# Sums, spreads and the mixing of r, k and v put in other places of a two-layer hybrid trunk

## What was changed

Five places are edited.

- In `behind_norm_tiles` the sums for the second half of the tokens come after tile 0 and not after tile 1, their spread after tile 3 and not after tile 5. For the kernel's first norm (q == 0) each tile is taken in both halves at once.
- In `behind_norm_mm` (the four FFNs and the DeltaNet's input) the spread of the norm is issued inside unit 3, ahead of tile 5 of its first half, and not ahead of the unit.
- In `out_act`, for the projections with one unit a tile (`gdn_out` and `wo`), the high parts of the next product's first two units are taken at j == 2 and not at j == 3, and wait for one unit less.
- The last unit of r and of k goes tile by tile through both halves (`tiles_in_turn_mm`); after each of the first seven tiles it counts the semaphore `x_used` up.
- ScalarE's part of the mixing of k and v waits for `x_used` tile by tile; tiles 0 to 4 come ahead of the copy of the last unit's result, tiles 5 to 7 behind it.

```diff
--- before.py
+++ after.py
@@ -286,7 +286,7 @@
             act.wait_ge(raw_in[n % 4], 16 * (n // 4 + 1))
             if name == "lora" and j > 1:
                 act.wait_ge(R["lw_up"], past(R["lw_up"], j - 1))
-            free = 2 * (BASE[name] - (j < 3))
+            free = 2 * (BASE[name] - (j < 3) - (name in ("ffn1_in", "ffn3_in") and j < 2))
             if free > 0:
                 act.wait_ge(acc, free)
             dst = EARLY[name][0][j] if j < 2 else whi[n % 2]
@@ -329,7 +329,7 @@
             with pool.Fori(1, COUNT[name] // 4) as i:
                 body(4 * i, False)
 
-        def unit_mm(pe, name, u, j, out, hi, lo, k0=0, start=True, stop=True, between=None):
+        def unit_mm(pe, name, u, j, out, hi, lo, k0=0, start=True, stop=True, between=None, between_half=1):
 
             base, kt = BASE[name], KT[name]
             n = base + u + j
@@ -337,7 +337,7 @@
             pe.wait_ge(w_lo, n + 1)
             for half in range(2):
                 for k in range(kt):
-                    if between is not None and half == 1:
+                    if between is not None and half == between_half:
                         between(k)
                     wh = whi[two][:, k * P:(k + 1) * P]
                     wl = wlo[two][:, k * P:(k + 1) * P]
@@ -369,17 +369,29 @@
 
         def behind_norm_mm(pe, name, q):
             behind_norm_tiles(pe, name, q)
-            spread_norm_pe(pe, q)
-            unit_mm(pe, name, 0, 3, pair(3), xh, xl)
+
+            def between(k):
+                if k == 5:
+                    spread_norm_pe(pe, q)
+            unit_mm(pe, name, 0, 3, pair(3), xh, xl, between=between, between_half=0)
 
         def behind_norm_tiles(pe, name, q, inside=None):
 
             base = BASE[name]
             bufs = [(EARLY[name][0][j], EARLY[name][1][j]) for j in range(2)] + [(whi[base % 2], wlo[base % 2])]
+            if q == 0:
+                for k in range(NM):
+                    pe.wait_ge(x_lo, SETS[name] + k + 1)
+                    for j in range(3):
+                        if k == 0:
+                            pe.wait_ge(w_lo, base + j + 1)
+                        if j == 1:
+                            square_sum_pe(pe, q, k)
+                        first_products(pe, j, k, *bufs[j])
+                return
             for hf in range(2):
                 for k in range(NM):
-                    if q or hf == 0:
-                        pe.wait_ge(x_lo, SETS[name] + NM * hf + k + 1)
+                    pe.wait_ge(x_lo, SETS[name] + NM * hf + k + 1)
                     if hf and k == 0 and q:
                         pe.wait_ge(h_upd, UPDATES * (q // 2 - 1) + len(TILE_GROUPS[0]))
                     if hf and k == NM - 1 and inside is not None:
@@ -390,9 +402,9 @@
                         if j == 1 and hf == (q > 0):
                             square_sum_pe(pe, q, k)
                         first_products(pe, j, k, *bufs[j], halves=(hf,))
-                    if q and hf == 0 and k == 1:
+                    if q and hf == 0 and k == 0:
                         post_sums_pe(pe, q - 1, 1)
-                    if q and hf == 0 and k == 5:
+                    if q and hf == 0 and k == 3:
                         spread_post_pe(pe, q - 1, 1)
             if q:
                 pe.wait_ge(h_upd, UPDATES * (q // 2))
@@ -654,10 +666,13 @@
                     n = base + 4 * i + j
                     if not (last and j >= 2) and not (isinstance(i, int) and 4 * i + j < ahead):
                         split_hi(act, name, 4 * i, j + 2)
+                    if last and j == 2 and per_tile == 1:
+                        early_hi(act, then, 0)
+                        early_hi(act, then, 1)
                     if last and j == 3:
                         act.activation(warm[:, q // 2:q // 2 + 1], eps[:, 0:1], ACT.Sqrt)
                         if then is not None:
-                            for jj in range(3):
+                            for jj in range(2 if per_tile == 1 else 0, 3):
                                 early_hi(act, then, jj)
                     if j % per_tile == per_tile - 1:
                         mt = j // per_tile
@@ -1940,7 +1955,7 @@
             "q_in", "q_ar", "q_zero", "q_be", "q_am", "q_g_mm", "q_g", "q_v_mm", "q_b_mm", "q_wq_mm", "q_v_cp", "q_b_cp", "q_wq_cp",
             "q_n_mm", "q_n", "q_y_mm", "ys_up", "q_uvm", "q_ds_mm", "q_se", "q_add", "q_out", "g2_in", "mu_mm", "yc",
             "ysq", "var_mm", "gn_rt", "gn_rs", "gn_bc", "gn1", "gn3", "g_mm",
-            "g_cp", "bo_b", "bo_g", "yg")
+            "g_cp", "bo_b", "bo_g", "yg", "x_used")
         own = len(steps) - len(spare)
         R = dict(**{n: sem("r_" + n) for n in steps[:own]},
                             **{n: take_over(S[old], last) for n, (old, last) in zip(steps[own:], spare)})
@@ -1982,8 +1997,12 @@
                 hi, lo = (pre_hi[u], pre_lo[u]) if u < 2 else (whi[n % 2], wlo[n % 2])
                 pool.tensor_tensor(lo[:, 0:NM * P], raw[n % 4][:, 0:NM * P], hi[:, 0:NM * P].bitcast(F32), ALU.subtract).then_inc(w_lo, 1)
 
-        def mix_act(act, i):
-            for m in range(NM):
+        def mix_act(act, i, tiles=range(NM)):
+            for m in tiles:
+                if i and m < NM - 1:
+                    act.wait_ge(R["x_used"], past(R["x_used"], (NM - 1) * (i - 1) + m + 1))
+                elif i:
+                    act.wait_ge(acc, 2 * BASE["rkv"[i]])
                 act.wait_ge(R["mix"], past(R["mix"], 8 * i + m + 1))
                 act.activation(wh(xh, m), tb[m % 2][:, :, :], ACT.Copy).then_inc(x_hi, 1)
 
@@ -1991,10 +2010,8 @@
             return pair(m % (3 if i == 2 else 4))
 
         def rkv_act(act, i, name, dst):
-            if i:
-                act.wait_ge(acc, 2 * BASE[name])
-            mix_act(act, i)
             if i == 0:
+                mix_act(act, 0)
                 rkv_hi(act, 0, 2)
             rkv_hi(act, i, 3)
             if i == 0:
@@ -2008,8 +2025,12 @@
                     rkv_hi(act, i + 1, 0)
                     rkv_hi(act, i + 1, 1)
                     rkv_hi(act, i + 1, 2)
+                if m == NM - 1 and i < 2:
+                    mix_act(act, i + 1, range(5))
                 act.wait_ge(acc, 2 * (BASE[name] + max(m, 1 if i == 2 else 0) + 1))
                 act.activation(wh(dst, m), rkv_pair(i, m), ACT.Copy).then_inc(R["r_cp"], 1)
+                if m == NM - 1 and i < 2:
+                    mix_act(act, i + 1, range(5, NM))
                 if i == 2:
                     key_square_act(act, m)
 
@@ -2023,6 +2044,22 @@
         def key_sum_pe(pe, m):
             pe.wait_ge(R["kq_sq"], past(R["kq_sq"], m + 1))
             sum_rows(pe, 6, two_cols[:, 30 - 2 * m:62 - 2 * m], tb[m % 2], m == 0, m == NM - 1).then_inc(R["kq_mm"], 1)
+
+        def tiles_in_turn_mm(pe, name, u, out):
+
+            n = BASE[name] + u
+            pe.wait_ge(w_lo, n + 1)
+            for k in range(NM):
+                wh_, wl_ = (t[n % 2][:, k * P:(k + 1) * P] for t in (whi, wlo))
+                for half in range(2):
+                    o, r = out[:, half, :], 2 * k + half
+                    pe.matmul(o, wh_, xh[:, r, :], start=(k == 0), stop=False)
+                    pe.matmul(o, wh_, xl[:, r, :], start=False, stop=False)
+                    mm = pe.matmul(o, wl_, xh[:, r, :], start=False, stop=(k == NM - 1))
+                    if k == NM - 1:
+                        mm.then_inc(acc, 1)
+                if k < NM - 1:
+                    mm.then_inc(R["x_used"], 1)
 
         def rkv_pe(pe, i, name):
             if i:
@@ -2034,6 +2071,9 @@
                 free = 8 * i + m - (2 if i == 2 else 3)
                 if free > 0:
                     pe.wait_ge(R["r_cp"], past(R["r_cp"], free))
+                if m == NM - 1 and i < 2:
+                    tiles_in_turn_mm(pe, name, m, rkv_pair(i, m))
+                    continue
                 unit_mm(pe, name, m - m % 4, m % 4, rkv_pair(i, m), xh, xl)
                 if i == 2 and m > 2:
                     key_sum_pe(pe, m - 3)
```

## The computation

```python
def trunk(h, ...):
    for i in range(DEPTH):                       # DEPTH = 2
        h = h + 0.5 * rms_norm(swiglu(rms_norm(h, ng[0]), w_in, w_out), ng[1])
        u = rms_norm(h, ng[2])
        out = gdn_mixer(u, ...) if i % 2 == 0 else rwkv_mixer(u, ...)
        h = h + rms_norm(out, ng[3])
        h = h + 0.5 * rms_norm(swiglu(rms_norm(h, ng[4]), w_in, w_out), ng[5])

def rwkv_mixer(x, shift_prev, ...):
    x_prev = jnp.concatenate([shift_prev[:, None], x[:, :-1]], axis=1)
    xs = x[:, :, None] + (x_prev - x)[:, :, None] * lerp      # six mixed inputs
    rkv = jnp.einsum('btsd,sde->btse', xs[:, :, :3], w_rkv)   # r, k, v
    ...
```

## Where the time went without the edit

| what | value |
|---|---|
| median of 3 runs | 2796.61 us (2793.44 to 2798.59) |
| the profiled execution | 2801.65 us, its span 2799.4 us |
| mean granted TensorE clock | 0.969 |
| TensorE (PE) busy | 2632.7 us, 94% of the span |
| VectorE (DVE) busy | 1144.1 us, 41% |
| ScalarE (ACT) busy | 889.7 us, 32% |
| GpSimd (POOL) busy | 1013.8 us, 36% |
| DMA | 202.98 MB, mean 73 GB/s |

### Its profile

The page is one execution under the profiler, slowest core; times in us unless marked ns, Lnnn a source line. Parts: engine busy times, 40 slices in busy tenths (PEclk is TensorE's granted clock), DMA queues, the critical chain, the costliest instruction groups (busy, mean ns, idle before and its releaser), DMA issues. The chain is left out here.

```text
span 2799.4 us, 62132 instructions
## 1 busy us (share of the span) xinstructions
PE 2632.7 (94%) x27185; PEld 2545.8 (91%) x27185; DVE 1144.1 (41%) x1458; ACT 889.7 (32%) x1281; POOL 1013.8 (36%) x478
## 2 busy tenths in 40 slices
PE   9999999997989999999999999899488889999998
PEld 8999998997888899999899999899378858999998
DVE  3333127845554533321533322731755455433313
ACT  4222223233323422222422222433533333422221
POOL 2444432333434244443244443133044252344432
PEclk9999999998997999999999999999799989999999
DMA  4222222221012222222222222122000022122321
GB/s 147 86 89 91 94 72 73 90 66 38 2 53 108 69 90 85 90 101 77 68 83 90 91 101 73 53 85 80 11 3 4 4 80 77 61 90 83 104 86 53
DMA packets 55195, 202.98 MB, mean 73 GB/s; under 512 B 6384, under 2 KB 8560, under 8 KB 55024
## 3 DMA queue, kind: packets, MB, share of 16 engines
q1 hardware_dynamic: 55024, 200.38, 21.2%
HBM read 190.68 MB, written 9.67 MB: 72 GB/s over the span
## 5 line engine op out<-in xcount | busy, mean ns | idle before, releaser
L317 POOL TENSOR_TENSOR wlo<-raw,whi 128x1024 fp32r<-128x1024 f32 (+1 forms) x261 | 708.9, 2716 | 1025.3 <-ACT whi L282 1025.3
L346 PE MATMUL ps<-xh,whi 128*128 128x272 f32 x3600 | 1040.2, 289 | 4.2 <-POOL wlo L317 2.4
L348 PE MATMUL ps<-xh,wlo 128*128 128x272 f32 x3600 | 1044.0, 290 | 0.0
L347 PE MATMUL ps<-xl,whi 128*128 128x272 f32 x3600 | 1036.4, 288 | 0.0
L346 PEld LDWEIGHTS ps<-xh,whi 128*128 128x128 f32 x3600 | 679.0, 189 | 7.6 <-issue 4.9
L347 PEld LDWEIGHTS ps<-xl,whi 128*128 128x128 f32 x3600 | 680.0, 189 | 0.0
L348 PEld LDWEIGHTS ps<-xh,wlo 128*128 128x128 f32 x3600 | 678.0, 188 | 0.0
L282 ACT ACTIVATE whi<-raw 128x1024 fp32r<-128x1024 f32 (+1 forms) x261 | 297.4, 1140 | 1117.9 <-PE ps L348 1105.8
L348 PE MATMUL ps<-mh,wlo 128*128 128x272 f32 x1408 | 406.1, 288 | 0.0
L346 PE MATMUL ps<-mh,whi 128*128 128x272 f32 x1408 | 405.8, 288 | 0.0
L347 PE MATMUL ps<-ml,whi 128*128 128x272 f32 x1408 | 405.4, 288 | 0.0
(11 more groups left out here) (488 smaller groups left out, 3342.7 us busy)
## 6 DMA issues: line engine op xcount, KB each, us to landing
raw<-w SPq DMA_DIRECT2D x245, 512.0 KB, 3.5
raw<-w SPq DMA_DIRECT2D x64, 704.0 KB, 4.0
mS<-state_gdn SPq DMA_DIRECT2D x8, 512.0 KB, 5.3
gdn_s_s<-mS SPq DMA_DIRECT2D x8, 512.0 KB, 2.7
h<-xT SPq DMA_DIRECT2D x4, 544.0 KB, 9.4
yT<-h SPq DMA_DIRECT2D x8, 272.0 KB, 2.2
go_r<-w SPq DMA_DIRECT2D x4, 512.0 KB, 6.1
S<-state_rwkv SPq DMA_DIRECT2D x8, 256.0 KB, 4.1
```

The costliest lines, as they stand in the source:

```text
L317: pool.tensor_tensor(wlo[two][:, 0:kt * P], raw[slot][:, 0:kt * P], whi[two][:, 0:kt * P].bitcast(F32), ALU.subtract).then_inc(w_lo, 1)
L346: pe.matmul(o, wh, hi[:, r, :], start=(start and k == 0), stop=False)
L347: pe.matmul(o, wh, lo[:, r, :], start=False, stop=False)
L348: mm = pe.matmul(o, wl, hi[:, r, :], start=False, stop=(stop and k == kt - 1))
```

## On the chip

The edit saved 0.63% of the run time.

The changed kernel took 2780.2 us (median of 4 runs, 2774.08 to 2781.52) beside 2796.24 us for the kernel before, a ratio of 0.9937 (95% interval 0.9923 to 0.9951): 16.0 us less. In a second comparison, on another occasion, the same two took 2778.9 and 2801.1 us, a ratio of 0.9918 (0.9902 to 0.9935): 22.2 us less. The profiled executions' spans, 2799.4 and 2777.8 us, are 21.6 us apart.

A forecast was written before the change was run, and what follows sets the result against it. TensorE, busy 94% of the span, was taken as the bound, leaving its waits and half clock to win: 10.7 + 2.7 + 2.5 + 6.9 + 0.5 = 23.3 us, less 2 us, giving 2775 us, range 2766 to 2787.

The forecast's parts named there:

- Sums and spread earlier: At five handovers from output projection to next input: removes TensorE's second and third low-part waits, about 0.85 + 1.3 us each, 10.7 us.
- The norm's spread inside unit 3: Issuing the next norm's spread inside unit 3 hides TensorE's wait for the reciprocal, 2.7 us.
- High parts earlier behind the two short projections: Behind gdn_out and wo: ScalarE free 2 us sooner, removing most of the 3.0 us wait for last squares, 2.5 us.
- Mixing of k and v beside the last unit of the product before: Between r, k and v: mixing starts some 4 us before the unit ends, removing idle time and half clock, 6.9 us.
- First layer: In the first layer the new order takes out only about 0.5 us.
- The 2 us taken off for later splits of unit 5: The norm's copy comes 3 us later, so ScalarE splits unit 5's weights just when wanted, four places; 2 us lost.

## Review

### Why the prediction was right

The forecast was 2775 us with a range of 2766 to 2787 us, 21.6 us less than before; the change brought 16.0 us in the first comparison (2780.2 us) and 22.2 us in the second. The main cause is the earlier sums and the earlier spread of the second half at the five handovers between an output projection and the next input: they cut TensorE's wait for the low part of the input from 16.4 us in 15 waits to 5.5 us in 10. With these two moves alone in the kernel before the same wait fell to 5.5 us and the kernel took 7.8 us less (ratio 0.9972, interval 0.9963 to 0.9982).

- **Sums and spread earlier, 10.7 us.** Right in mechanism and in size of the waits, 10.9 us. Ahead of the lora units VectorE had waited 0.85 us for the sums and 2.47 us for the spread; after the change it waits 0 and 0.21 us. What it brings in time is less, 7.8 us. At one of the five places, lora, the clock took its part back in the traces; whether that is the whole difference is not shown.
- **The norm's spread inside unit 3, 2.7 us.** Right: that wait was 2.7 us in 4 places and is gone.
- **High parts earlier behind the two short projections, 2.5 us of the 3.0 us wait for the last squares.** This term was too large: the wait fell to 1.5 us, in five small pieces of at most 0.6 us. But the sums alone, with the high parts where they were, made that wait 3.6 us, as they are now asked for before ScalarE has the last squares; against that the high parts' share is 2.1 us.
- **Mixing of k and v beside the last unit of the product before, 6.9 us.** Half wrong. Between k and v all of the 2.1 us went. Between r and k 3.2 us of idle time and 1.6 us of clock were forecast and 0.7 us and 1.7 us came. The step that failed is "mixing (1.5 us a tile) starts some 4 us before that unit ends, and TensorE finds its tiles ready". Between k and v it started 4.5 us before the end, but between r and k only 2.4 us before it, since ScalarE had spent 4.6 us on tanh and sigmoid of the lora products. Then, beside GpSimd's subtractions for k's first units, two instructions of VectorE took 2.50 and 2.82 us and not 0.71 and 0.79 us. With tanh and sigmoid taken two units earlier mixing started 4.5 us before the end, VectorE was held for 1.2 us less, and the idle time between r and k was 0; the kernel's time, 2779.8 us, stayed that of the changed kernel. How the 2.56 us divide between the late start and the hold is open. With the whole part undone the kernel took 5.7 us more, of which the traces account for 4.4 us.
- **First layer, 0.5 us.** Right: the second wait for a low part there, 0.5 us, is gone in every trace with the edit. Idle time fell by 1.0 us between the first two traces, but the first wait differs from one execution to the next: 1.9 to 3.9 us in three traces without the edit, 3.5 to 4.3 us in five with it.
- **The 2 us taken off for later splits of unit 5.** This loss was forecast because ScalarE copies the norm's spread later and then splits unit 5's weights late. It is near in size, but in one place and not in four. At the DeltaNet's input TensorE waits 3.8 or 3.9 us for unit 5's low part in every trace with the norm's spread inside unit 3, and 2.0 us in the kernel before and with the sums alone moved: 1.8 us lost. In the FFNs nothing came: TensorE has no wait between 41 and 60 us of the changed kernel's span, where unit 5 of the first FFN lies, and its waits for weights between 898 and 1740 us, where the next two FFNs lie, are the 0.3 us that they were.
- **The clock.** Outside the stretch between r and k it was not in the forecast at all, and it is the largest unforeseen term. From lora's first matmul to r's first the changed kernel took 46.0 us at a mean clock of 0.85, the kernel before 44.0 us at 0.96: 2.0 us longer with 2.4 us less idle time, so 4.4 us of gain given back. In its second trace it took 44.5 us at 0.88, so 2.9 us. Without the 48 small matmuls there the clock stayed at 1.00 and the stretch took 38.3 us. The DeltaNet's scan, which the change doesn't touch, was 3.8 us shorter, 222.5 for 226.3 us, at a clock of 0.90 for 0.87.

So the sum came near for partly the wrong reasons. By the first two traces the waits give 17.1 us (18.9 us less the 1.8 us at the DeltaNet's input), the clock another 1.7 us between r and k, the scan is 3.8 us shorter, and lora gives 4.4 us back: 18.2 us, between the two timed gains of 16.0 and 22.2 us. That the sum fits is partly luck: the unforeseen gain in the scan nearly cancels the unforeseen loss behind lora. The remaining 3.4 us of the 21.6 us between the two profiled spans are not all accounted for; some 1.4 us of them are clock in the first 46 us (0.96 for 0.93). The two comparisons differ by 6 us because the kernel before took 4.9 us more and the changed one 1.3 us less in the second; why they did stays open.

### What to carry to other kernels

At a handover where one engine's short messages (sums, a spread row) pass through TensorE's queue in order, place them by when their inputs are ready and not by where they read well: VectorE's waits of 0.85 and 2.47 us were worth 2.2 us of TensorE's idle time at each of five places. Before work is moved forward to overlap a product, look at what each engine does in that stretch: ScalarE was busy elsewhere and began 2 us late, and an instruction of VectorE that overlaps one of GpSimd may last until 0.6 us after the other one's end. Where one helper pays, as here the spread inside unit 3 (2.7 us), look for what it delays (unit 5's weights, 1.8 us). And count the clock with the idle time: 2.4 us of waits removed ahead of a burst of small matmuls made its stretch 0.5 to 2.0 us longer.

### What the runs showed of the hardware

- **VectorE beside GpSimd.** VectorE's subtraction and multiply-add of 128x544 tiles, each with two inputs in SBUF, took 2.50, 2.82, 3.12 (between k and v) and 3.30 us when started during a subtraction of GpSimd, and 0.71 to 0.79 us otherwise. Each ended 0.6 us after the end of a subtraction, not in proportion to the overlap; those of 3.12 and 3.30 us had begun 0.2 and 0.3 us before one subtraction ended and were held through the next. The Trainium skill says in "SBUF — State Buffer", section "SBUF: two separate sides", that for a VectorE instruction with two inputs in SBUF, against a GpSimd instruction that reads SBUF, the two engines' shared ports are an exclusive lock that the one that starts first holds for its whole instruction while the other is blocked. The traces agree, with the numbers just given.
- **Full activity by the records, half clock by the grant.** In the changed kernel TensorE had no idle time from 1744.4 us on, and the clock fell at some 1767 us all the same. In the window from 1766 to 1780 us which begins inside the first burst of small matmuls (128x8 outputs, one each 0.11 us at full clock and 0.21 us at half), it is busy throughout and is granted 0.53:

```profile
1766.00:1780.00 14.00, 14.00 (x72) 13.34 (x72) 3.49 (x5) 4.44 (x7) 4.72 (x2) 0.53 0.16 61
```

  The lower level is 1.2 GHz, the upper 2.4 GHz. "TensorE: Matmul & The Clock Gate", section "Part 1: The HAM clock gate", of the Trainium skill says that the clock is set by how busy TensorE has been recently. By its records this trace doesn't agree, with 0.53 granted at 100% busy; the measurement decides. The kernel before has the same bursts, kept full clock through them in both traces and fell for 3.4 us about 1 us behind the second one. So the bursts don't bring the long fall about alone. What in the new timing does was not tried.
- **The clock's pattern repeats in places, and differs in others.** The two traces of the kernel before agree to 0.1 us in the lora stretch and in the DeltaNet part, half clock included. But the later RWKV scan took 345.5 us in one and 349.0 us in the other, and the lora stretch 46.0 and 44.5 us in the two traces of the changed kernel. So stretches that a change doesn't touch can gain or lose 3 us, and a profiled execution can stand apart from the timed ones: with the sums alone the profiled one took 2784.8 us and the others 2789.6 to 2795.4 us.
